# A four-layer decoder trunk on eight cores: the residual update in quarters, with sums on POOL

**Profile.** How to read it: one execution, slowest core, us unless ns; L and a number is a source line. 1 busy time by engine, 2 the same in 40 slices (tenths; PEclk the granted TensorE clock), 3 DMA queues, 4 the chain that set the end, 5 groups by cost and what they waited for, 6 DMA issues and landing times.

```text
span 4930.3 us, 94322 instructions; the slowest of 8 cores (4917.6 to 4930.3 us)
## 1 busy us (share of the span) xinstructions
PE 4809.9 (98%) x35308; PEld 3201.0 (65%) x35308; DVE 1756.9 (36%) x2966; ACT 1594.2 (32%) x3155; POOL 826.3 (17%) x1456
## 2 busy tenths in 40 slices
PE   8999999999999999998999999999999999999899
PEld 5666666666666566665666676666666666666566
DVE  2157313174141641417222364141631326222432
ACT  2233322233232532325232334232432235232522
POOL 2111111111111211111111111111111112111111
PEclk9999999999999999998999999999999999999899
DMA  7453444444444444442465453444444453445333
GB/s 139 71 77 59 67 73 67 72 68 66 71 69 71 68 65 72 68 71 55 75 152 97 65 84 58 76 73 77 74 70 78 71 82 59 76 67 82 61 63 76
DMA packets 196394, 368.33 MB, mean 75 GB/s; under 512 B 24304, under 2 KB 28720, under 8 KB 195952
## 3 DMA queue, kind: packets, MB, share of 16 engines
q0 software_dynamic: 184432, 334.84, 42.9%
q1 hardware_dynamic: 11376, 26.67, 1.7%
q10 hardware_dynamic: 144, 0.79, 0.1%
HBM read 686.49 MB, written 12.19 MB: 142 GB/s over the span
## 4 chain that ended last, share of the span: by engine, by line
PE 94%; issue 2%; DMA 2%; DVE 1%; ACT 1%; POOL 0%; POOLq 0%; DVEq 0%; ACTq 0%
PE ps L224 94%; DMA big<-wall 1%; DVE big L224 1%; ACT big L224 1%; DMA big<-xin 0%; POOL big L224 0%; POOL big L181 0%; POOLq L195 0%; DVEq L142 0%; ACTq L142 0%; POOLq L142 0%; ACT L224 0%
## 5 line engine op out<-in xcount | busy, mean ns | idle before, releaser
L224 PE MATMUL ps<-big 128*128 128x384 bf16 (+5 forms) x35308 | 4809.9, 297 | 112.2 <-ACT big L224 50.7
L224 PEld LDWEIGHTS ps<-big 128*128 128x128 bf16 (+1 forms) x35308 | 3201.0, 100 | 1721.0 <-issue 159.0
L224 ACT ACTIVATE big<-ps 128x384 f32<-128x384 f32 (+6 forms) x1762 | 815.1, 464 | 2946.3 <-PE ps L224 2915.0
L224 DVE TENSOR_TENSOR big<-ps,big 128x384 bf16<-128x384 f32 (+3 forms) x1160 | 601.7, 521 | 2124.9 <-PE ps L224 2011.7
L181 POOL DMA_DIRECT2D big<-wall x1272 | 679.3, 536 | 3283.4 <-PE ps L224 3237.5
L224 ACT ACTIVATE big<-big 128x384 bf16<-128x384 f32 (+13 forms) x764 | 474.5, 666 | 310.7 <-DVE big L224 283.7
L224 DVE TENSOR_TENSOR big<-big,ps 128x1536 f32<-128x1536 f32 (+2 forms) x234 | 377.0, 1617 | 157.0 <-PE ps L224 155.0
L224 ACT ACTIVATE big<-ps,big 128x384 f32<-128x384 f32 (+5 forms) x624 | 341.6, 554 | 60.0 <-PE ps L224 11.0
L224 POOL TENSOR_TENSOR big<-big 128x3 f32<-128x3 f32 (+2 forms) x167 | 142.6, 855 | 806.2 <-DVE big L224 805.3
L224 DVE TENSOR_TENSOR big<-big 128x1536 f32<-128x1536 f32 (+15 forms) x233 | 268.6, 1155 | 10.9 <-DVE big L224 0.8
L224 DVE TENSOR_SCALAR big<-ps 128x3 f32<-128x3 f32 (+1 forms) x144 | 22.8, 158 | 687.4 <-PE ps L224 686.3
(11 more groups left out here) (8 smaller groups left out, 2.7 us busy)
## 6 DMA issues: line engine op xcount, KB each, us to landing
big<-wall POOLq DMA_DIRECT2D x1272, 256.0 KB, 3.9
big<-xin SPq DMA_DIRECT2D x11, 768.0 KB, 9.9
yout<-big SPq DMA_DIRECT2D x8, 768.0 KB, 4.6
big<-xin SPq DMA_DIRECT2D x4, 512.0 KB, 5.4
o_sa_s<-sa SPq DMA_DIRECT2D x1, 1664.0 KB, 34.8
big<-xin SPq DMA_DIRECT2D x2, 640.0 KB, 11.0
yout<-big SPq DMA_DIRECT2D x2, 640.0 KB, 3.2
yout<-big SPq DMA_DIRECT2D x2, 512.0 KB, 2.6
```

Source lines behind the costliest of these rows:

```text
L224: return lambda e: getattr(e, name)(*args, **kwargs)
```

**Starting point.**

- time, median of three: 4,932.89 us
- the profiled execution: its own time: 4,931.84 us
- the profiled execution: span of its slowest core: 4,930.3 us
- spans of the eight cores: 4,917.6 to 4,930.3 us
- PE busy: 4,809.9 us (98%)
- DVE busy: 1,756.9 us (36%)
- ACT busy: 1,594.2 us (32%)
- POOL busy: 826.3 us (17%)
- mean granted TensorE clock: 0.990 to 0.991

**Task.**

```python
for i in range(DEPTH):
    g = norm_g[i]
    f = swiglu(rmsnorm(h, g[0]), ffn_w_in[i, 0], ffn_w_down[i, 0])
    h = h + FFN_HALF * rmsnorm(f, g[1])
    xm = rmsnorm(h, g[2])
    ...  # m = the mixer of this layer: conformer convolution, gated convolution, gMLP, causal pooling
    h = h + rmsnorm(m, g[3])
    f = swiglu(rmsnorm(h, g[4]), ffn_w_in[i, 1], ffn_w_down[i, 1])
    h = h + FFN_HALF * rmsnorm(f, g[5])
```

**Change tried.** Four things. `postnorm` goes over the channels in four quarters of two groups instead of two halves of four; the multiplies stay on DVE, and the sums of the first three quarters move to POOL. `presq` takes its squares in quarters. The LayerNorm of layer 0's mixer is put in a function whose operations are all marked `hot`, and its two passes go in quarters; layer 3's mixer is marked `hot` too. Three transfers of `setup_late` (mask and chunk weights, a bias, a copy from one DRAM tensor to another) wait for the weight block 80 instead of block 6 or nothing.

```diff
-            yield mkop('pool', lambda: [(wmT[:, :, :], cwst), (cm[0:64, :, :], cms)], [('w', 6)], ..., gate=lambda: loaded[0] > 6)
+            yield mkop('pool', lambda: [(wmT[:, :, :], cwst), (cm[0:64, :, :], cms)], [('w', 80 % NRING)], ..., gate=lambda: loaded[0] > 80)
...
-            yield mkop('sp', lambda: [(o_sa_s[:, :, 0:26, :], sa[:, :, 4:30, :])], [], [], 0.1, key='d2d', out=True, nbytes=1.7e6)
+            yield mkop('sp', lambda: [(o_sa_s[:, :, 0:26, :], sa[:, :, 4:30, :])], [('w', 80 % NRING)], [], 0.1, key='d2d', out=True, nbytes=1.7e6)
...
             def postnorm(src, rd):
                 b = yield from rms(src, rd)
-                for hf in range(2):
-                    cs = slice(4 * hf, 4 * hf + 4)
-                    yield mkop('dve', lambda cs=cs: I.tensor_tensor(out=f[:, cs, :], in0=f[:, cs, :], in1=rbc(b, 4), op=ALU.mult), ...)
-                    yield mkop('dve', lambda cs=cs: I.tensor_tensor(out=h[:, cs, :], in0=h[:, cs, :], in1=f[:, cs, :], op=ALU.add), ...)
+                for (c0, c1), eng in zip([(0, 2), (2, 4), (4, 6), (6, 8)], ['pool', 'pool', 'pool', 'dve']):
+                    cs, k = slice(c0, c1), c1 - c0
+                    yield mkop('dve', lambda cs=cs, k=k: I.tensor_tensor(out=f[:, cs, :], in0=f[:, cs, :], in1=rbc(b, k), op=ALU.mult), ...)
+                    yield mkop(eng, lambda cs=cs: I.tensor_tensor(out=h[:, cs, :], in0=h[:, cs, :], in1=f[:, cs, :], op=ALU.add),
+                               fch(c0, k) + hid[cs], hid[cs], c_dve(k * n) if eng == 'dve' else 0.2 + k * n / 800.0)
...
             def presq(src=None, src_id=None):
-                for hf in range(2):
-                    cs = slice(4 * hf, 4 * hf + 4)
+                for c0, c1 in [(0, 2), (2, 4), (4, 6), (6, 8)]:
+                    cs, k = slice(c0, c1), c1 - c0
                     yield mkop('act', lambda cs=cs: I.activation(out=xn[:, cs, :], in_=src[:, cs, :], func=AF.Square), ...)
...
-                for hf in range(2):
-                    cs = slice(4 * hf, 4 * hf + 4)
+                def ln():
...
+                    for hf in range(4):
+                        cs = slice(2 * hf, 2 * hf + 2)
...
+                yield from hot(ln())
...
-                yield from (mixer_a, mixer_b, mixer_c, mixer_d)[l](lrow)
+                m_ = (mixer_a, mixer_b, mixer_c, mixer_d)[l](lrow)
+                yield from (hot(m_) if l == 3 else m_)
```

More of the change, by code:

```diff
@@ L587, in setup_late @@
             p.op('dve', I.tensor_tensor(out=vT[:, :, R_NG + 21], in0=vT[:, :, R_DSC], in1=vT[:, :, R_NG + 21], op=ALU.mult), reads=['vT'], writes=['vT'])
-            yield mkop('pool', lambda: [(wmT[:, :, :], cwst), (cm[0:64, :, :], cms)], [('w', 6)], ['wmT', 'cm'], 1.8, key='cw', nbytes=300e3, gate=lambda: loaded[0] > 6)
+            yield mkop('pool', lambda: [(wmT[:, :, :], cwst), (cm[0:64, :, :], cms)], [('w', 80 % NRING)], ['wmT', 'cm'], 1.8, key='cw', nbytes=300e3, gate=lambda: loaded[0] > 80)
             with nc.allow_non_contiguous_dma(reason="tiny broadcast load"):
                 src = cbs.partition_broadcast(128)
-            yield mkop('sp', lambda: [(Tb[:, :, :].rearrange("p a b -> p (a b)"), src)], [('w', 6)], [('Tb', hh) for hh in range(8)], 0.1, key='cb', nbytes=500e3, gate=lambda: loaded[0] > 6)
-            yield mkop('sp', lambda: [(o_sa_s[:, :, 0:26, :], sa[:, :, 4:30, :])], [], [], 0.1, key='d2d', out=True, nbytes=1.7e6)
+            yield mkop('sp', lambda: [(Tb[:, :, :].rearrange("p a b -> p (a b)"), src)], [('w', 80 % NRING)], [('Tb', hh) for hh in range(8)], 0.1, key='cb', nbytes=500e3, gate=lambda: loaded[0] > 80)
+            yield mkop('sp', lambda: [(o_sa_s[:, :, 0:26, :], sa[:, :, 4:30, :])], [('w', 80 % NRING)], [], 0.1, key='d2d', out=True, nbytes=1.7e6)
             for hh in range(8):
@@ L754, in postnorm @@
                 b = yield from rms(src, rd)
-                for hf in range(2):
-                    cs = slice(4 * hf, 4 * hf + 4)
[L757 to L760, removed]
+                for (c0, c1), eng in zip([(0, 2), (2, 4), (4, 6), (6, 8)], ['pool', 'pool', 'pool', 'dve']):
+                    cs, k = slice(c0, c1), c1 - c0
+                    yield mkop('dve', lambda cs=cs, k=k: I.tensor_tensor(out=f[:, cs, :], in0=f[:, cs, :], in1=rbc(b, k), op=ALU.mult),
+                               fch(c0, k) + [b], fch(c0, k), c_dve(k * n), rel=[b] if c1 == 8 else [])
+                    yield mkop(eng, lambda cs=cs: I.tensor_tensor(out=h[:, cs, :], in0=h[:, cs, :], in1=f[:, cs, :], op=ALU.add),
+                               fch(c0, k) + hid[cs], hid[cs], c_dve(k * n) if eng == 'dve' else 0.2 + k * n / 800.0)
             def presq(src=None, src_id=None):
                 src, src_id = (h, lambda c, k: hid[c:c + k]) if src is None else (src, src_id)
-                for hf in range(2):
-                    cs = slice(4 * hf, 4 * hf + 4)
+                for c0, c1 in [(0, 2), (2, 4), (4, 6), (6, 8)]:
+                    cs, k = slice(c0, c1), c1 - c0
                     yield mkop('act', lambda cs=cs: I.activation(out=xn[:, cs, :], in_=src[:, cs, :], func=AF.Square),
-                               src_id(4 * hf, 4), xch(4 * hf, 4), c_act(4 * n, False))
+                               src_id(c0, k), xch(c0, k), c_act(k * n, False))
             def prenorm(row, src=None, src_id=None):
@@ L939, in mixer_a @@
-                for c in range(8):
-                    yield mkop('act', lambda c=c: I.activation(out=xn[:, c, :], in_=f[:, c, :], func=AF.Silu, scale=vrow(c, R_ALG), bias=vrow(c, R_ALB)),
-                               fch(c) + ['vT'], xch(c), c_act(n, False) + 0.1)
+                def ln():
+                    b = P_ps.new()
+                    yield tok_sums(b, [xn, sq], xch(0, 8) + gch(so, 0, 8))
+                    yield mkop('dve', lambda: I.tensor_copy(out=S[:, 8:8 + nblk], in_=ps[b.i][:, 0:nblk]), [b], [sid], 0.2)
+                    yield mkop('dve', lambda: I.tensor_tensor(out=S[:, 16:16 + nblk], in0=S[:, 8:8 + nblk], in1=S[:, 8:8 + nblk], op=ALU.mult), [sid], [sid], 0.2)
+                    yield mkop('dve', lambda: I.scalar_tensor_tensor(out=S[:, 0:nblk], in0=ps[b.i][:, 4:4 + nblk], scalar=EPS, in1=S[:, 16:16 + nblk],
+                                                                     op0=ALU.add, op1=ALU.subtract), [b, sid], [sid], 0.2, rel=[b])
+                    yield pow_op(nblk)
+                    yield mkop('dve', lambda: I.scalar_tensor_tensor(out=S[:, 16:16 + nblk], in0=S[:, 8:8 + nblk], scalar=-1.0, in1=S[:, 0:nblk],
+                                                                     op0=ALU.mult, op1=ALU.mult), [sid], [sid], 0.2)
+                    br = P_ps.new()
+                    bn = P_ps.new()
+                    yield bcast(br, 0)
+                    yield bcast(bn, 16)
+                    for hf in range(4):
+                        cs = slice(2 * hf, 2 * hf + 2)
+                        yield mkop('dve', lambda cs=cs: I.tensor_tensor(out=f[:, cs, :], in0=f[:, cs, :], in1=rbc(br, 2), op=ALU.mult),
+                                   fch(2 * hf, 2) + [br], fch(2 * hf, 2), c_dve(2 * n), rel=[br] if hf == 3 else [])
+                        yield mkop('dve', lambda cs=cs: I.tensor_tensor(out=f[:, cs, :], in0=f[:, cs, :], in1=rbc(bn, 2), op=ALU.add),
+                                   fch(2 * hf, 2) + [bn], fch(2 * hf, 2), c_dve(2 * n), rel=[bn] if hf == 3 else [])
+                    for c in range(8):
+                        yield mkop('act', lambda c=c: I.activation(out=xn[:, c, :], in_=f[:, c, :], func=AF.Silu, scale=vrow(c, R_ALG), bias=vrow(c, R_ALB)),
+                                   fch(c) + ['vT'], xch(c), c_act(n, False) + 0.1)
```

**Outcome.** New time over old: 1.0048, so close to no change.

The changed kernel takes 4,958.31 us (median) against 4,933.22 us: slower by a ratio of 1.0048, 95% interval 1.0036 to 1.006. The profiled execution took 4,956.87 us with a span of 4,955.3 us.

What follows compares the result with a forecast made beforehand. TensorE was taken to bound the kernel, busy 4,809.9 of 4,930.3 us. From 4,933 us, 28 us of waits and 8 us of clock were subtracted and 8 us for reordering and held-up weight issues added: 4,905 us, range 4,868 to 4,940.

Steps and rivals of the forecast that it cites:

- 8.5 us become 5.2 us, if POOL keeps up: At a layer boundary, a 384-token tile's residual update through the last square shortens from 8.5 to 5.2 us with quarters.
- the half of 3.2 us: Residual-update chain at a boundary: half of its 3.2 us saving is lost if POOL sums take twice VectorE's time.
- A third of the 85 us goes: TensorE waits at a few layer boundaries without other tiles' ready matmuls, about 85 us: a third goes, saving 28 us.
- Reordering takes back about 8 us: Whole kernel: reordering and POOL's held-up weight issues together cost about 8 us of the gain.
- The feared way to slower: At a boundary, three 2 us POOL sums precede weight loads; 16.6 us of weight waits grow fourfold, time about 4,980 us.
- The 8 us of clock: TensorE's granted clock, 0.97 over 2000 to 2600 us, mean 0.991, some 44 us in all: perhaps 8 us come back.

**Why the prediction was wrong.**

The forecast was 4,905 us, a gain of 28 us, in a range of 4,868 to 4,940 us; the kernel took 4,958 us, a loss of 25 us. That it stays within 2% came out, but with the sign wrong, so it says nothing for the reasoning.

**Main cause.** The order of PE's instructions is fixed by a scheduler from modelled costs, and the change brought costs that the chip does not keep: 1.16 us for a POOL sum of 768 elements (measured 1.86 us) and 0.98 us for the DVE sum beside it (measured 2.70 us). So the norms' column sums, the one-column matmuls behind the squares, were put into PE's stream too early, and PE, which keeps that order, stood before them. At the first boundary between two blocks, from the first multiply of the residual update on, the plan left 8.48 us until the column sums, the work took 9.64 us, and PE waited 1.24 us; over the kernel the wait before column sums rose from 41.3 to 58.2 us, which is 16.9 of the 18.8 us by which PE's idle time grew. Two runs show that it is the order. With only those modelled costs raised, to 1.84 us and 3.7 us, same instructions on the same engines, the wait fell to 29.8 us and the time to 4,939.5 us, which the interval does not tell from the kernel before (ratio 1.0004, 0.9983 to 1.0025). And the kernel before, with nothing but its modelled costs for the two multiplies and two sums cut to 0.55, had 133.9 us of that wait and took 2.6% longer. The order accounts for some 17 of the 25 us; the few that remain are not resolved.

**"8.5 us become 5.2 us, if POOL keeps up": the step that failed first.** This was the chain from the first multiply of the residual update to the last square of the next norm. It did not get shorter: 9.64 us at the first boundary, against 9.08 us before. I had allowed for POOL at half DVE's pace, with its third sum ending near 6.5 us (2.0 us later than 4.5 us, which is more than the half of 3.2 us that I counted as lost). That pace was right (1.86 us), but the sum ended at 7.88 us, because POOL issued weight loads before its first and its third sum. And the DVE sum, which I had put at 0.9 us beside them, began during POOL's second sum and ended 0.82 us behind the third, so that the four sums ran one after another. Quarters alone bring next to nothing: with all sums on DVE the chain took 8.98 us, as eight operations of 0.95 us on one engine are no shorter than four of 1.75 us, and only the last square is.

**"A third of the 85 us goes": wrong in kind.** Of PE's 111.8 us of waits I had left 25 us at the start and let the change win a third of the rest, with most boundaries hidden behind other tiles. The change instead opened boundaries that had been hidden: in eight stretches with feed-forward blocks, where the kernel before waited on ACT for 0.8 us, it waited for 14.6 us. And a fall of one wait was no gain: with all sums on DVE the wait for column sums fell to 18.1 us, while PE's idle time stayed at 119.5 us (120.4 before), as the wait of the 384-column matmuls for DVE rose from 14.0 to 31.9 us and the wait before the broadcasts, for POOL above all, from 15.7 to 23.0 us.

**"Reordering takes back about 8 us": the right term, with the wrong content.** That figure was for reordering and held-up weight issues together; the order alone cost some 17 us. I took a new order for noise and did not ask whether the modelled costs that make it are true for the new operations. The diff had them in view (`0.2 + k * n / 800.0`), while the prediction doubted POOL's pace for the chain alone.

**Weight loads and clock.** The feared way to slower was weight loads held up behind POOL's sums, with 16.6 us of weight waits growing fourfold. It did not happen: they were 4.1 us in the changed kernel and 19.5 us with its order corrected. The 8 us of clock did not come back: 0.97 over 2,000 to 2,600 us in both kernels, and a mean of 0.990 against 0.991 on the slowest core.

**The other parts.** LayerNorm in quarters, the hot marks and the late constants alone gave a ratio of 0.9971 (0.9931 to 1.0012), a gain of perhaps 10 us that the interval does not secure. If it is real, the residual update in quarters with sums on POOL costs some 17 us even in the corrected order (4,939.5 against 4,922.5 us), and in quarters with all sums on DVE some 15 us (4,937.2 us); why is open. The late constants cost one wait of 6.44 us there, when a norm's power stood behind POOL's mask work.

**What to carry to other kernels.**

Where a program fixes each engine's order from modelled costs, a change that moves work to another engine is also a change of the plan: measure the moved operation beside its neighbours, and put that in the model first. At the boundary shown a plan 1.6 us too long brought no wait, and one 1.2 us too short brought a wait of 1.2 us on the engine that sets the time. And a chain shortened at one link pays only if the next link is not waited for in its place.

**What the hardware showed.**

A DVE sum of 128x768 with both inputs in SBUF took 0.95 us with all sums on DVE. With sums on POOL it took 2.70 us on average and 6.77 us at the longest; at the feed-forward boundary near 1,358 us it took 4.50 us and ended only behind the POOL sums. A DVE multiply of that size with one input in PSUM took 0.95 us in both of these kernels, POOL's sums beside it or not.

The Trainium skill, "SBUF — State Buffer", section "Who interferes with whom", says that a DVE instruction with two SBUF inputs contends with a GpSimd instruction that reads SBUF. It says there too that one with at most one SBUF input, outside the modes that use two ports, does not. The trace agrees with both, with 2.70 us and 0.95 us.

The Trainium skill, "SBUF — State Buffer", section "SBUF: two separate sides", says that whichever of the two starts first gets the shared ports for its whole instruction. Here the DVE sum that began at 259.68 us, during POOL's second sum, did not finish in the 0.55 us between POOL's second and third sums (POOL issued a weight load there), and the third took its usual 1.82 us: the waiting DVE sum stayed behind POOL's next one as well, which that sentence does not lead one to expect.

The Trainium skill, "GPSIMD Engine Reference", section "4.1 Engine selection", puts two-input elementwise work on GpSimd at about twice DVE's time. The trace agrees: 1.86 us on POOL, 0.95 us on DVE.
